# Steps over pairs of tiles in a decoder trunk with retrieved experts

## The chip, the core and the metric

One core of a Trainium2 chip runs the whole program. The metric is the device time of one execution in microseconds (us). All data are float32. TensorE (PE) multiplies matrices, VectorE (DVE) and ScalarE (ACT) do elementwise work, GpSimd (POOL) issues indexed DMAs, SyncE (SP) issues the others; all DMAs run on the core's 16 DMA engines.

## What is computed

x has 512 rows of 1024, in four tiles of 128 rows. There are two layers; a norm ends the trunk. Cut from the reference:

```
for l in range(DEPTH):                                   # 2
    h = rms_norm(x, attn_norm_g[l])
    x = x + hybrid_mixer(h, w_in[l], ...)                # 6 forgetting, 4 latent, 6 stick-breaking heads
    h = rms_norm(x, ffn_norm_g[l])
    x = x + peer_ffn(h, w_query[l], keys1[l], keys2[l], u[l], v[l])
return rms_norm(x, final_norm_g)

# hybrid_mixer: proj = h @ w_in; causal attention over the rows up to the block's; rms_norm; y @ w_out
# peer_ffn, for each row of h:
    q = (xt @ w_query).reshape(t, 8, 256)                # scores of q against 2 x 128 keys
    best, pos = lax.top_k(cand_score, 16)                # 16 experts for each of 8 heads: 128 experts
    act = jnp.einsum('cd,chkd->chk', xi, u[ids])         # a dot with 128 gathered rows of u
    a = jax.nn.gelu(act) * g
    return jnp.einsum('chk,chkd->cd', a, v[ids])         # a sum of 128 gathered rows of v
```

A tile thus needs 256 indexed DMAs of 128 rows of 4 KB: 128 from u, 128 from v.

## The kernel before

The work is written out by hand for each engine. A step n is one tile of one layer (STEPS = 8, tile n % 4), and all five engines walk through the steps in order. **A step** has a mixer (norm, projections fq, fk, fv, cc, kf, sq, sk, sv; then cum, ncT, cqT, qup, kvup for the latent heads), attention over BLOCKS_SEEN(n) = n % 4 + 1 blocks of 128 rows (16 heads, `attention`), the output projection (`output`: y, its norm, yT, wo0 to wo2, which are added to x_all, then the norm into h_dot), and routing (`routing`: queries wq0 to wq5, key scores in two halves g = 0 and 1, top 16 and the ids by DVE, L1148 to L1201). At its end stand the gates, the norm of the next tile (L971) and the transposed ids (`crossed`, L1241).

**Weights.** A step reads 16 blocks of weights, [128, 8 x 384] or [128, 8 x 256], through w_ring with two slots (SP, `weights`); block i + 2 is loaded when PE has used block i (pa_full). PE uses a block in cols_T (L473, 8 x 3 matmuls of 128 columns) or rows_of (L484, 8 matmuls of 384 columns).

**Experts.** The rows of tile m = n - 1 are handled within step n. They go through `ring`, 16 slots of [128, 1024]: POOL issues four indexed DMAs a group (L419 for u, L438 for v), 32 groups of u and then 32 of v, each group when the group four before it has been used (s_dot or s_mm). DVE multiplies a u row with acc and reduces it (L1230, `dot_rows`, a CUSTOM and a READ_ACCUMULATOR instruction each); ACT has copied h_dot into acc before. After 128 dots ACT takes gelu (`weigh`), DVE multiplies with the gates (L1221), PE transposes (coT), ACT writes the coefficients into spread, and PE sums v rows into acc (L678, `sum_rows`), which DVE adds to x_all (L1235).

**What sets the order.** Each engine calls `rows(n, label)` at 32 places of a step (POINTS), and tables say which groups stand there: 32 groups of dots at the 10 places norm to head3, 32 groups of sums at the 21 places head7 to last:

```
U_POINTS = POINTS.index("head3") + 1
V_FIRST = POINTS.index("head7")
U_AT = [[g for g in range(GROUPS) if g * U_POINTS // GROUPS == i] if i < U_POINTS else [] for i in range(len(POINTS))]
```

An engine works strictly in that order: dots wait for their rows, and what stands behind them waits too. After step 7 the rows of tile 7 come alone (the tail), and the last norms.

Of the kernel before, what the change touches and what calls it, by code (L numbers as in the profile page):

```python
# [129 lines left out]
class Places:  # L130
# [5 lines left out]
    def next(self, label):  # L136
        assert POINTS[self.i % len(POINTS)] == label, (POINTS[self.i % len(POINTS)], label)
        self.i += 1
        return (self.i - 1) % len(POINTS)


class Ring:
# [15 lines left out]
    def done(self, n, label):

        i = self.labels.index(label)  # L160
        return n * self.per[self.by[i]] + self.by[:i].count(self.by[i]) + 1

    def before(self, n, label):

        i = self.labels.index(label) - self.bufs
        return None if i < 0 else (self.by[i], self.done(n, self.labels[i]))


PA = Ring(2, [("fq", "a"), ("fk", "a"), ("fv", "a"), ("cc", "v"), ("kf", "v"), ("sq", "a"), ("sk", "a"),
              ("sv", "a"), ("cum", "v"), ("qup", "v"), ("kvup", "a")]  # L170
          + [(f"s{i}", "v") for i in range(HEADS)] + [(f"wo{i}", "v") for i in range(3)]
          + [(f"wq{i}", "a") for i in range(6)])
PB = Ring(2, [("hT0", "v"), ("hT1", "v"), ("ncT", "v"), ("cqT", "v"), ("qTm", "a"), ("kTm", "a")]
          + [(f"p{i}", "a") for i in range(6)] + [("coT", "a")] + [(f"p{i}", "a") for i in range(6, HEADS)]
          + [("yT0", "v"), ("yT1", "v"), ("gT0", "a"), ("gT1", "a")])
PY = Ring(1, [("y", "v"), ("ks0", "a"), ("ks1", "a"), ("ct", "v")])

PY_FULL = 3

DVE_LINKS = 97  # L180
ACT_LINKS = 20
# [3 lines left out]
def trunk(nc, x_d, w_blocks, w_in_kf, fgate_b, attn_gT, lat_gT, out_gT, ffn_g, final_g, w_uq, w_ukv, keys_T, u_d, v_d, consts_d, out_d):  # L185
    with ExitStack() as ctx:
# [9 lines left out]
        h = sb("h", [P, D])  # L196
        hT = sb("hT", [P, KC, P])
        h_dot = sb("h_dot", [P, D])
# [6 lines left out]
        qT_fox = sb("qT_fox", [P, FH // 2, P])  # L205
        qT_sb = sb("qT_sb", [P, SH // 2, P])
        qT_mla = sb("qT_mla", [MD, MH, P])
# [15 lines left out]
        fl = sb("fl", [P, 4, FH])  # L223
        stat = sb("stat", [P, 32])
# [6 lines left out]
        best = sb("best", [P, PH, TOPK])  # L231
        pos = sb("pos", [P, 4, TOPK], U32)
        gsum = sb("gsum", [P, 2, PH])
        ids = sb("ids", [P, PICKS], U32)
        ids_T = sb("ids_T", [P, PICKS], U32)
        gates = sb("gates", [P, PICKS])
        ids_f = sb("ids_f", [P, PICKS])
        layer_off = sb("layer_off", [P, DEPTH])
        stage_u = sb("stage_u", [P, PICKS], U32)
        stage_v = sb("stage_v", [P, PICKS], U32)  # L240
# [24 lines left out]
        qT_peer = scr[:, 4:6, :].rearrange("p a (b k) -> p (a b) k", k=P)  # L265
# [48 lines left out]
        s_stage_u = sem("s_stage_u")  # L314
        s_stage_v = sem("s_stage_v")
# [24 lines left out]
        def _(sp):  # L340
# [13 lines left out]
            def layer_loads(l):  # L354
                load(w_uq_sb[:], w_uq[l].rearrange("(c p) n -> p c n", p=P))
                load(w_ukv_sb[:], w_ukv[l])
                load(keys_sb[:], keys_T[:, l])
                load(ffn_gain[:], ffn_g[l:l + 1, :].to_broadcast([P, D]))

            def weights(n):  # L360
                layer = n // TILES
                for i, (m, c, w) in enumerate(BLOCKS):

                    if i == WSLOTS and FIRST(n):
                        other_loads()
                    if i == WSLOTS and isinstance(n, int) and n == TILES:
                        sp.wait_ge(pa_full, PA.full(n - 1, "kvup"))
                        sp.wait_ge(py_full, PY_FULL * n)
                        sp.wait_ge(s_h, 4 * n)
                        layer_loads(1)  # L370
                    if i >= WSLOTS:
                        sp.wait_ge(pa_full, PA.full(n, BLOCK_FILLS[i - WSLOTS]))
                    elif not FIRST(n):
                        sp.wait_ge(pa_full, PA.full(n - 1, BLOCK_FILLS[i - WSLOTS]))
# [9 lines left out]
            for n in range(STEPS):  # L384
                weights(n)

            sp.wait_ge(s_ids, 2 * STEPS)
            sp.dma_start(ffn_gain[:], final_g.unsqueeze(0).to_broadcast([P, D])).then_inc(s_load, 16)
# [6 lines left out]
        LAYER_LOADS = 16 * 4  # L395
# [3 lines left out]
        def _(pool):  # L399
# [5 lines left out]
            def rows_of_u(m, i):  # L405

                if i % (GROUPS // 2) == 0:
                    k = i // (GROUPS // 2)
                    pool.wait_ge(s_ids, 2 * m + k + 1)
                    pool.wait_ge(s_dot, m * PICKS + (k + 1) * HALF)  # L410
                    nc.gpsimd.tensor_copy(stage_u[:, k * HALF:(k + 1) * HALF], ids[:, k * HALF:(k + 1) * HALF]  # L411
                                          ).then_inc(s_stage_u, 1)
                    pool.wait_ge(s_stage_u, 2 * m + k + 1)
# [4 lines left out]
                for j in range(G):  # L418
                    pool.indirect_dma_start(  # L419
                        out=ring[:, u_slot(i, j), :], out_offset=None, in_=u_d,  # L420
                        in_offset=bass.IndirectOffsetOnAxis(ap=stage_u[:, i * G + j:i * G + j + 1], axis=0)
                        ).then_inc(s_row[u_slot(i, j)], 16)

            def rows_of_v(m, i):

                if i % (GROUPS // 2) == 0:
                    k = i // (GROUPS // 2)
                    pool.wait_ge(s_idT, m + 1)
                    pool.wait_ge(s_mm, m * GROUPS + (k + 1) * (GROUPS // 2))
# [20 lines left out]
        def _(pe):  # L450
# [6 lines left out]
            def transposes(n, label, srcs, rows=P):  # L457
                fill(n, PB, "pb", pb_free, label)
                for i, s in enumerate(srcs):
                    mm = nc.tensor.transpose(pb[0:rows, PB.slot(label), i * P:(i + 1) * P], s, ident)  # L460
                return mm

            def weights(n, i):
                pe.wait_ge(s_w[i % WSLOTS], (n * (NB // WSLOTS) + i // WSLOTS + 1) * 16)

            def cols_T(n, i, label):
# [4 lines left out]
                for j in range(w // P):  # L471
                    for c in range(KC):
                        mm = nc.tensor.matmul(pa[:, PA.slot(label), j * P:(j + 1) * P],  # L473
                                              block_of(i)[:, c, j * P:(j + 1) * P], hT[:, c, :],
# [3 lines left out]
            def rows_of(n, i, label):  # L478
# [4 lines left out]
                for c in range(KC):  # L483
                    mm = nc.tensor.matmul(pa[:, PA.slot(label), 0:w], hT[:, c, :], block_of(i)[:, c, :],  # L484
# [3 lines left out]
            def mixer(n):  # L488
                tile, layer = n % TILES, n // TILES

                pe.wait_ge(s_h, 4 * n + 1)
                for j in range(2):
                    transposes(n, f"hT{j}", [h[:, (4 * j + i) * P:(4 * j + i + 1) * P] for i in range(4)]
                               ).then_inc(pb_full, 1)
                pe.wait_ge(pb_free["v"], PB.done(n, "hT1"))
# [5 lines left out]
                rows_of(n, 2, "fv")  # L501
                rows(n, "fv")
                rows_of(n, 3, "cc")
                pe.wait_ge(s_wkf, 16 * (n + 1))
                fill(n, PA, "pa", pa_free, "kf")
# [20 lines left out]
                if FIRST(n):  # L526
                    pe.wait_ge(s_load, NLOADS)
# [822 lines left out]
```

## Time and profile before

| | us |
|---|---|
| median of 3 runs | 3293.49 (3287.59 to 3297.42) |
| profiled execution | 3292.73 |
| its span | 3290.7 |
| mean granted TensorE clock | 0.741 |
| DVE busy / POOL / PE / ACT | 2002.5 / 1968.1 / 1866.4 / 354.8 |
| DMA | 1273.85 MB, mean 387 GB/s |
| of it by indexed DMAs (software queue) | 1073.87 MB |

The span runs from the first to the last instruction on record. A busy PE counts matmuls that overlap as one; the share of DMA is the mean of 16 engines.

### The profile page before, as it was taken

The numbers are of one execution on the slowest core, as the hardware profiler recorded it, in microseconds if no ns is written. First come the engines' busy times: TensorE is split into PE (matmuls) and PEld (weight loads), VectorE is DVE, ScalarE is ACT, GpSimd is POOL, SyncE is SP. The second block draws the span as 40 slices with busy tenths as digits, with TensorE's granted clock in tenths as the row PEclk, the third lists the DMA queues.
The fourth block names the chain that finished last, engine by engine and source line by source line (L and its number), as shares of the span: only waits on it lengthen the run. The fifth ranks groups of instructions, "written<-read, shape, count | busy, mean of one in ns | idle before, by whom it ended". The sixth has DMA issues, their size and how long they took to land.

```text
span 3290.7 us, 30622 instructions
## 1 busy us (share of the span) xinstructions
PE 1866.4 (57%) x10529; PEld 1084.7 (33%) x10529; DVE 2002.5 (61%) x4889; ACT 354.8 (11%) x906; POOL 1968.1 (60%) x2096
## 2 busy tenths in 40 slices
PE   7733478537775387741686247853677538760054
PEld 5632225323344144431253222532334324430011
DVE  1397824887268861878329782488726886289800
ACT  1200110002100031000110011000210003100000
POOL 1035675666656566556756567466666656657775
PEclk9766589765897679775798658976589767885567
DMA  6369999999999999999999999999999999999998
GB/s 224 116 237 413 410 404 405 412 412 377 411 405 412 412 382 412 410 414 410 409 393 412 412 409 396 395 412 412 378 408 403 412 412 383 403 402 391 410 410 346
DMA packets 318074, 1273.85 MB, mean 387 GB/s; under 512 B 35809, under 2 KB 37601, under 8 KB 301537
## 3 DMA queue, kind: packets, MB, share of 16 engines
q0 software_dynamic: 294912, 1073.87, 82.3%
q1 hardware_dynamic: 23008, 198.03, 14.8%
q8 instruction: 85, 1.39, 0.2%
q14 instruction: 69, 0.56, 0.0%
HBM read 1269.66 MB, written 2.10 MB: 386 GB/s over the span
## 4 chain that ended last, share of the span: by engine, by line
DVE 33%; DMA 26%; PE 17%; POOL 14%; issue 6%; ACT 2%; DVEq 0%; POOLq 0%; ACTq 0%
DMA ring<-in_u_dram,stage_u 17%; DVE ring L1230 16%; POOL ring L438 9%; DMA ring<-in_v_dram,stage_v 6%; POOL ring L419 6%; PE acc L678 5%; PE pa L473 4%; PE pa L484 3%; DMA w_ring<-in_w_blocks_dram 2%; PE pb L460 2%; DVE top_i L1151 2%; DVE scr L1155 2%; DVE pos L1151 2%; DVE top L1148 2%; DVE scr L1189 1%
## 5 line engine op out<-in xcount | busy, mean ns | idle before, releaser
L438 POOL DMA_INDIRECT ring<-in_v_dram,stage_v x1024 | 984.3, 961 | 560.2 <-issue 282.8
L1230 DVE CUSTOM_DVE_ANT_0 ring<-ring,acc 128x1024 f32<-128x1024 f32 x1024 | 1208.4, 1219 | 181.7 <-DMA ring<-in_u_dram,stage_u 144.9
L419 POOL DMA_INDIRECT ring<-in_u_dram,stage_u x1024 | 965.1, 943 | 566.1 <-DVE dots L1230 296.5
L678 PE MATMUL acc<-ring,spread 128*32 128x512 f32 x4096 | 626.2, 746 | 314.8 <-DMA ring<-in_v_dram,stage_v 314.6
L473 PE MATMUL pa<-hT,w_ring 128*128 128x128 f32 x3584 | 448.1, 289 | 209.8 <-DVE scr L992 195.5
L473 PEld LDWEIGHTS pa<-hT,w_ring 128*128 128x128 f32 x3584 | 436.9, 204 | 244.8 <-issue 222.1
L678 PEld LDWEIGHTS acc<-ring,spread 128*32 128x32 f32 x4096 | 140.0, 125 | 698.0 <-issue 694.1
L484 PE MATMUL pa<-w_ring,hT 128*128 128x384 f32 (+1 forms) x768 | 284.7, 535 | 109.9 <-DMA w_ring<-in_w_blocks_dram 56.8
L484 PEld LDWEIGHTS pa<-w_ring,hT 128*128 128x128 f32 x768 | 166.2, 221 | 226.8 <-issue 91.0
L1148 DVE MAX8 top<-scr 128x8 f32<-128x128 f32 x256 | 52.7, 279 | 241.2 <-ACTq L862 240.6
L460 PE MATMUL pb<-consts,scr 128*128 128x128 f32 (+1 forms) x408 | 103.0, 375 | 87.8 <-DVEq L1043 81.1
L460 PE MATMUL pb<-consts,c_cur 128*6 128x128 f32 x8 | 2.9, 364 | 238.6 <-DVE c_cur L1016 238.6
L558 PE MATMUL pa<-kT_fox,qT_fox 64*128 64x128 f32 (+3 forms) x96 | 68.2, 812 | 107.3 <-DVE nmax L1058 100.6
L460 PEld LDWEIGHTS pb<-consts,scr 128*128 128x128 f32 (+1 forms) x408 | 62.9, 182 | 197.9 <-DVEq L1043 92.4
L1131 DVE TENSOR_TENSOR x_all<-x_all,pa 128x384 f32<-128x384 f32 (+1 forms) x24 | 12.2, 510 | 178.2 <-PE pa L484 178.2
L1235 DVE TENSOR_TENSOR x_all<-x_all,acc 128x1024 f32<-128x1024 f32 x8 | 9.7, 1215 | 160.3 <-PE acc L678 160.3
L411 POOL COPY stage_u<-ids 128x64 uint32<-128x64 uint32 x16 | 3.9, 245 | 172.0 <-DVE ids L1201 171.9
L1065 DVE SCALAR_TENSOR_TENSOR scr<-scr 128x128 f32<-128x128 f32 (+3 forms) x48 | 23.7, 493 | 132.2 <-PE pb L460 129.4
L707 PE MATMUL pb<-consts,gel 128*128 128x128 f32 x1 | 0.5, 475 | 163.5 <-DVE gel L1221 163.5
L809 ACT COPY scr<-pb 128x128 f32<-128x128 f32 (+3 forms) x128 | 53.9, 421 | 338.2 <-PE pb L460 338.2
L1230 DVE DVE_READ_ACCUMULATOR2_ANT dots<- 128x1 f32 x1024 | 84.7, 83 | 0.0
L460 PEld LDWEIGHTS pb<-consts,c_cur 128*6 128x6 f32 x8 | 0.7, 84 | 239.3 <-DVE c_cur L1016 239.3
(151 smaller groups left out, 1779.6 us busy)
## 6 DMA issues: line engine op xcount, KB each, us to landing
w_ring<-in_w_blocks_dram SPq DMA_DIRECT2D x104, 1536.0 KB, 9.2
w_ring<-in_w_blocks_dram SPq DMA_DIRECT2D x24, 1024.0 KB, 8.5
ring<-in_u_dram,stage_u POOLq DMA_INDIRECT x1024, 15.1
ring<-in_v_dram,stage_v POOLq DMA_INDIRECT x1024, 11.2
x_all<-in_x_dram SPq DMA_DIRECT2D x4, 512.0 KB, 13.2
out_dram<-x_all SPq DMA_DIRECT2D x4, 512.0 KB, 6.6
w_kf<-in_w_in_kf_dram SPq DMA_DIRECT2D x8, 152.0 KB, 10.7
ffn_gain<-in_ffn_g_dram SPq DMA_DIRECT2D x2, 512.0 KB, 12.4
```

What stands on the lines that cost most here:

```text
L419: pool.indirect_dma_start(out=ring[:, u_slot(i, j), :], out_offset=None, in_=u_d, in_offset=bass.IndirectOffsetOnAxis(ap=stage_u[:, i * G ...
L438: pool.indirect_dma_start(out=ring[:, v_slot(i, j), :], out_offset=None, in_=v_d, in_offset=bass.IndirectOffsetOnAxis(ap=stage_v[:, i * G ...
L460: mm = nc.tensor.transpose(pb[0:rows, PB.slot(label), i * P:(i + 1) * P], s, ident)
L473: mm = nc.tensor.matmul(pa[:, PA.slot(label), j * P:(j + 1) * P], block_of(i)[:, c, j * P:(j + 1) * P], hT[:, c, :], start=(c == 0), stop= ...
L484: mm = nc.tensor.matmul(pa[:, PA.slot(label), 0:w], hT[:, c, :], block_of(i)[:, c, :], start=(c == 0), stop=(c == KC - 1))
L558: nc.tensor.matmul(o, qT_fox[r, i // 2, :], kT_fox[r, i // 2, 0:w], start=True, stop=False)
L678: mm = nc.tensor.matmul(acc[j * QUAD:(j + 1) * QUAD, c * 512:c * 512 + 512], spread[:, q % 2, j, first:first + QUAD], ring[:, v_slot(i, j) ...
L809: nc.scalar.copy(pt[:, i % 2, 0:w], pb[:, PB.slot(f"p{i}"), 0:w]).then_inc(pb_free["a"], 1)
L1148: ins = nc.vector.max(v[:, a:b], s)
L1151: ins = nc.vector.max_index(i[:, a:b], v[:, a:b], s)
L1155: ins = nc.vector.match_replace(out=s, in_to_replace=v[:, a:b], in_values=s, imm_value=GONE)
L1230: nc.vector.tensor_tensor_reduce(row, row, acc[:], 1.0, 0.0, ALU.mult, ALU.add, dots[:, i * G + j:i * G + j + 1]).then_inc(s_dot, 1)
```

## The change

Steps are now the five entries of PLAN: tiles 0 and 1 alone, then (2, 3), (4, 5), (6, 7). In a pair's step every weight block is loaded once and PE uses it for both tiles; the mixers' projections run pairwise, attention is done for one tile (t = 0) and then the other (t = 1), wo and the queries pairwise, and DVE does routing in the order half 0 of both tiles, half 1 of both. Places have a tile number where there are two (head5.1, g0a0). Buffers that two tiles need at once are doubled (hT, qT, lat, stat, best, ids, gates); h now lies in scr; stage_u and stage_v are gone (POOL reads ids and ids_T, two of each); h_dot is gone: DVE writes acc itself from x_all, a stored scale and ffn_gain (open_acc), which is loaded on its own semaphore.

The rows of experts have stretches of their own: PHASES gives for each tile m the first and last place of its dots, the place of gelu, and the first and last place of its sums. In the order of time: dots of 0 from norm to head14 of step 1, its sums from wo of step 1 to sv of step 2; dots of 1 from cum0 to head14.0 of step 2, sums from head1.1 to last; dots of 2 from norm to kvup1 of step 3, sums from head5.0 to y0; dots of 3 from z0 to head14.1, sums from wo to last; 4 and 5 in step 4 as 2 and 3 in step 3. Tiles 6 and 7 (TAIL) come after the last step.

```
-POINTS = (["norm", "fk", "fv", "cc", "sk", "sv", "cum", "kvup"]
-          + [f"head{i}" for i in HEAD_POINTS] + ["y", "z", "wo", "ffn"]
-          + ["g0a", "g0b", "g0c", "g0d", "g1a", "g1b", "g1c", "g1d", "last"])
...
+PLAN = [(0,), (1,), (2, 3), (4, 5), (6, 7)]
...
+PHASES = {
...
+    1: ((2, "cum0"), (2, "head14.0"), (2, "head15.0"), (2, "head1.1"), (2, "last")),
+    2: ((3, "norm"), (3, "kvup1"), (3, "kvup1"), (3, "head5.0"), (3, "y0")),
...
+}
+TAIL = [m for m in range(STEPS) if m not in PHASES]
...
                     if i >= WSLOTS:
-                        sp.wait_ge(pa_full, PA.full(n, BLOCK_FILLS[i - WSLOTS]))
+                        sp.wait_ge(pa_full, PA.full(ts[-1], BLOCK_FILLS[i - WSLOTS]))
...
-                cols_T(n, 0, "fq")
-                rows(n, "norm")
-                cols_T(n, 1, "fk")
-                rows(n, "fk")
...
+                for n in ts:
+                    pe.wait_ge(pb_free["v"], PB.done(n, "hT1"))
+                    cols_T(n, 0, "fq")
+                rows("norm")
+                for n in ts:
+                    cols_T(n, 1, "fk")
+                rows("fk")
...
+            def output(ts):
                 for j in range(3):
-                    rows_of(n, 7 + j, f"wo{j}")
...
+                    for n in ts:
+                        pe.wait_ge(pb_free["v"], PB.done(n, "yT1"))
+                        rows_of(n, 7 + j, f"wo{j}")
+                rows("wo")
...
+            def open_acc(m):
+
+                nc.vector.scalar_tensor_tensor(
+                    out=acc[:], in0=x_all[:, m % TILES, :], scalar=ffn_scale[:, m:m + 1], in1=ffn_gain[:],
+                    op0=ALU.mult, op1=ALU.mult).then_inc(s_hot, 1)
+                dve.wait_ge(s_hot, m + 1)
...
+                for g in range(2):
+                    for t, n in enumerate(ts):
+                        routing(t, n, g)
```

The order on the engines, at the places that matter. First PE at the start of step 1 of the kernel before: the transposes of h, the projections (pa<-hT,w_ring and pa<-w_ring,hT), with no sums among them.

```order
77 L460 MATMUL pb<-consts,h 128x128 x8
78 L473 MATMUL pa<-hT,w_ring 128x128 x48
79 L484 MATMUL pa<-w_ring,hT 128x384 x16
80 L507 MATMUL pa<-w_kf,hT 128x38 x8
81 L473 MATMUL pa<-hT,w_ring 128x128 x48
82 L484 MATMUL pa<-w_ring,hT 128x384 x8
```

The five rows of projections are 7 blocks of weights and kf.

PE at the start of step 2 of the changed kernel (tiles 2 and 3): each block is used twice (x48 for one block), and the last 11 groups of sums of tile 0 (L752, 8 matmuls a group) stand between.

```order
164 L522 MATMUL pb<-consts,scr 128x128 x16
165 L535 MATMUL pa<-hT,w_ring 128x128 x48
166 L752 MATMUL acc<-ring,spread 32x512 x16
167 L535 MATMUL pa<-hT,w_ring 128x128 x48
168 L752 MATMUL acc<-ring,spread 32x512 x16
169 L546 MATMUL pa<-w_ring,hT 128x384 x16
170 L752 MATMUL acc<-ring,spread 32x512 x16
171 L546 MATMUL pa<-w_ring,hT 128x384 x8
172 L572 MATMUL pa<-w_kf,hT 128x38 x8
```

Sums moved into the mixer, and the matmuls of the second tile stand behind those of the first.

DVE there, in the changed kernel: from the norm of tile 3 to the opening of acc for tile 1 there is no dot. Before, dots stood at every place of a mixer.

```order
582 L1095 TENSOR_TENSOR hT<-pb,gT_attn 128x512 x2
583 L1111 COPY scr<-pa 128x384
...
605 L1359 TENSOR_TENSOR x_all<-x_all,acc 128x1024
606 L1138 COPY c_cur<-pa 128x6
607 L1139 COPY c_all<-pa 128x6
608 L1141 TENSOR_SCALAR ncT<-pb 6x128
609 L1144 TENSOR_TENSOR scr<-pb,gT_lat 128x384
610 L1342 SCALAR_TENSOR_TENSOR acc<-x_all,ffn_scale,ffn_gain 128x1024
```

The dots of a tile moved behind the pair's projections; add (L1359) and opening of acc now both stand in a mixer.

PE from the last head of step 1 to its first sums in the changed kernel: the transposed coefficients, yT, wo, and only then a group. Before, sums stood at every place from head7 on, y and z too.

```order
141 L653 MATMUL yp<-v_sb,scr 128x64 x4
142 L522 MATMUL pb<-consts,gel 128x128
143 L522 MATMUL pb<-consts,scr 128x128 x8
144 L546 MATMUL pa<-w_ring,hT 128x384 x16
145 L546 MATMUL pa<-w_ring,hT 128x256 x8
146 L752 MATMUL acc<-ring,spread 32x512 x16
```

The coefficients' transpose moved from head 5 to behind the last head, and the first sums from head 7 to behind wo.

## Rows read from the trace of the kernel before

**Rows 1.** The page: its span, DMA in 40 slices, bytes of the queues.
```profile
span 3290.7 us, 30622 instructions
...
DMA  6369999999999999999999999999999999999998
GB/s 224 116 237 413 410 404 405 412 412 377 411 405 412 412 382 412 410 414 410 409 393 412 412 409 396 395 412 412 378 408 403 412 412 383 403 402 391 410 410 346
...
q0 software_dynamic: 294912, 1073.87, 82.3%
q1 hardware_dynamic: 23008, 198.03, 14.8%
```

**Rows 2.** Stretches: from:to, us; busy (x) of PE, PEld, DVE, ACT, POOL; PEclk, DMA, GB/s.
```profile
0.00:216.00 216.00, 131.26 (x732) 107.48 (x732) 88.08 (x352) 35.20 (x109) 26.35 (x33) 0.79 0.49 184
216.00:405.00 189.00, 78.46 (x337) 56.13 (x338) 161.04 (x297) 12.07 (x35) 116.72 (x127) 0.63 0.96 385
...
1385.00:1579.00 194.00, 70.88 (x325) 54.04 (x325) 161.68 (x297) 12.16 (x37) 119.75 (x130) 0.63 1.02 411
1579.00:1777.00 198.00, 141.69 (x919) 71.32 (x919) 78.39 (x314) 24.07 (x75) 124.33 (x132) 0.88 1.01 403
```

**Rows 3.** Timeline, tail and first norm: start us, us, engine, line, operation [idle before].
```profile
216.48 0.75 DVE L971 TENSOR_SCALAR h<-x_all,stat 128x1024 f32<-128x1024 f32 x1
...
2953.59 0.75 DVE L971 TENSOR_SCALAR h<-x_all,stat 128x1024 f32<-128x1024 f32 x1
...
3263.93 1.92 PE L678 MATMUL acc<-ring,spread 128*32 128x512 f32 x16 [1.91 <-DMA ring<-in_v_dram,stage_v]
...
3269.05 3.21 PE L678 MATMUL acc<-ring,spread 128*32 128x512 f32 x16 [3.20 <-DMA ring<-in_v_dram,stage_v]
...
3282.48 1.22 DVE L1235 TENSOR_TENSOR x_all<-x_all,acc 128x1024 f32<-128x1024 f32 x1 [160.34 <-PE acc L678]
```

**Rows 4.** The page's DMA issues: queue, count, KB each, us to landing.
```profile
w_ring<-in_w_blocks_dram SPq DMA_DIRECT2D x104, 1536.0 KB, 9.2
w_ring<-in_w_blocks_dram SPq DMA_DIRECT2D x24, 1024.0 KB, 8.5
```

**Rows 5.** Stretches again, for L1230 (dots, DVE) and L678 (sums, PE and PEld) alone.
```profile
1385.00:1579.00 194.00, 151.90 (x256) 0.63 1.02 411
...
1188.00:1385.00 197.00, 73.61 (x512) 16.57 (x512) 0.89 1.00 400
```

**Rows 6.** Groups of instructions of DVE in 996 to 1188: busy us, mean ns, idle before.
```profile
L1230 DVE CUSTOM_DVE_ANT_0 ring<-ring,acc 128x1024 f32<-128x1024 f32 x128 | 151.0, 1219 | 25.0 <-DMA ring<-in_u_dram,stage_u 20.2 <-ACT kT_mla L779 2.3 <-DVE fl L995 0.2
```

**Rows 7.** Stretches of step 0, without experts, columns as in rows 2.
```profile
14.00:62.00 48.00, 43.99 (x268) 36.63 (x268) 4.80 (x16) 4.37 (x15) 0.00 (x0) 1.00 0.70 256
62.00:97.00 35.00, 28.73 (x105) 21.26 (x104) 13.68 (x57) 14.52 (x55) 0.00 (x0) 0.61 0.12 46
97.00:127.00 30.00, 20.64 (x64) 13.31 (x64) 8.38 (x23) 3.68 (x14) 0.00 (x0) 0.71 0.20 70
127.00:154.00 27.00, 21.22 (x157) 20.44 (x158) 2.15 (x7) 5.21 (x11) 0.00 (x0) 0.87 0.54 207
154.00:183.00 29.00, 16.23 (x141) 15.66 (x139) 28.07 (x118) 1.83 (x5) 0.00 (x0) 0.88 0.48 176
183.00:216.00 33.00, 0.45 (x1) 0.18 (x1) 30.27 (x129) 2.76 (x8) 15.49 (x17) 0.50 0.67 254
```

**Rows 8.** Stretches with heads 5 to 15 of tiles 1 and 3, columns as rows 2.
```profile
405.00:460.00 55.00, 42.98 (x258) 18.39 (x257) 16.27 (x41) 15.67 (x44) 37.49 (x39) 0.82 1.02 402
...
1188.00:1245.00 57.00, 47.42 (x326) 24.46 (x324) 27.07 (x41) 23.51 (x45) 37.00 (x39) 0.96 0.95 370
```

**Rows 9.** Timeline of PE in step 0: wo (L484), queries of one half (L473).
```profile
110.11 16.51 PE L484 MATMUL pa<-w_ring,hT 128*128 128x384 f32 x48 [0.78 <-DVE hT L1121]
...
133.40 16.86 PE L473 MATMUL pa<-hT,w_ring 128*128 128x128 f32 x128 [0.67 <-ACT hT L845]
```

**Rows 10.** Waits in 1188 to 1245: who waited for whom, us, times, longest.
```profile
DVE gel L1221 <- ACT gel L896: 3.0, 1, 3.0
```

More of the change, by code:

```diff
@@ L173 @@
[L173 to L181, printed above, removed]
+        i = self.index[n, label] - self.bufs
+        return None if i < 0 else (self.fills[i][2], self.done(*self.fills[i][:2]))
@@ L182 @@
+PY_FULL = numbered([(n, x) for n, x, _ in PY.fills if x != "y"])
 LOG_EXP = "natural_log_exp_and_others"
@@ L383, in _ @@
             sp.dma_start(gT_attn[:], attn_gT).then_inc(s_first, 16)
[L384 to L388, printed above, removed]
+            for s, ts in enumerate(PLAN):
+                weights(s, ts)
+            sp.wait_ge(s_hot, STEPS)
+            gain(final_g.unsqueeze(0))
             for t in range(TILES):
@@ L842, in routing, with output @@
-            def routing(n):
-                for j in range(2):
-                    take(n, PB, pb_full, f"gT{j}")
-                    nc.scalar.copy(hT[:, 4 * j:4 * j + 4, :].rearrange("p a n -> p (a n)"), pb[:, PB.slot(f"gT{j}"), :]
-                                   ).then_inc(pb_free["a"], 1)
+                rsqrt(NORM_NO[n, "y"], stat[:, t, 16:19], stat[:, t, 20:23])
+                places(f"y{t}")
+                places(f"z{t}")
+            def output(ts):
+                places("wo")
+                for t, n in enumerate(ts):
+                    act.wait_ge(pa_free["v"], PA.done(n, "wo2"))
+                    squares(x_all[:, n % TILES, :], stat[:, t, 0:1], junk).then_inc(s_ss, 1)
+                    act.wait_ge(s_ss, NORM_NO[n, "ffn"])
+                for t, n in enumerate(ts):
+                    rsqrt(NORM_NO[n, "ffn"], stat[:, t, 4:5], stat[:, t, 8:9])
@@ L848, in queries, with routing @@
+            def routing(ts):
+                for t, n in enumerate(ts):
+                    for j in range(2):
+                        take(n, PB, pb_full, f"gT{j}")
+                        nc.scalar.copy(hT[:, t, 4 * j:4 * j + 4, :].rearrange("p a n -> p (a n)"),
+                                       pb[:, PB.slot(n, f"gT{j}"), :]).then_inc(pb_free["a"], 1)
+                places("ffn")
                 def queries(i):
                     w = BLOCKS[10 + i][2]
-                    take(n, PA, pa_full, f"wq{i}")
@@ new lines, in mixer @@
+                rows("norm")
+                rows("fk")
+                rows("fv")
+                for t, n in enumerate(ts):
+                    take(n, PA, pa_full, "cc")
+                    nc.vector.tensor_copy(lat[t], pa[:, PA.slot(n, "cc"), 0:QR + KR]).then_inc(pa_free["v"], 1)
+                    take(n, PA, pa_full, "kf")
+                    nc.vector.tensor_copy(k_rope[:, t, :], pa[:, PA.slot(n, "kf"), 0:ROPE])
+                    nc.vector.tensor_tensor(fl[:, t, 0, :], pa[:, PA.slot(n, "kf"), ROPE:ROPE + FH],
+                                            gate_b[:, layer, :], ALU.add).then_inc(pa_free["v"], 1)
+                    dve.wait_ge(pa_free["v"], PA.done(n, "kf"))
+                    dve.sem_inc(s_fz, 1)
@@ L1256, in _ @@
             dve.sem_inc(s_dot, PICKS)
-            dve.sem_inc(s_acc_free, 1)
-            def step(n):
-                mixer(n)
-                attention(n)
-                output(n)
-                routing(n)
-                rows(n, "g1d")
-                rows(n, "last")
-                hand_over(n)
-                assert links[0] == DVE_LINKS, links
-                links[0] = 0
-                norm(n + 1)
-                if not FIRST(n):
-                    add_experts(n - 1)
-                crossed(n)
@@ L1295, in _ @@
+            for m in TAIL:
+                for i in range(GROUPS):
+                    dot_rows(m, i)
+                weights(m)
+                if m == STEPS - 1:
+                    for t in range(TILES - 1):
+                        final_norm(t)
+                add_experts(m)
             final_norm(TILES - 1)
```

1123 lines of the change are left out of this document (603 added, 520 removed), and 4 rows, old and new, of the table PHASES.

## Prediction

> **What bounds the kernel now.** I read the 40 slices first [rows 1]: from the fourth slice on the 16 DMA engines are 90% busy or more, and all but a few slices move 390 to 414 GB/s. Then two kinds of stretch, taken apart [rows 2]: in one DVE takes dots of expert rows of u (1385 to 1579, 411 GB/s), in the other PE sums expert rows of v (1579 to 1777, 403 GB/s). The first 216 us, before tile 0 has routed, run at 184 GB/s. From 216.48, when h of tile 1 is written, to 2953.59, after the last tile, are seven steps of 391.0 us [rows 3]. One moves 256 rows of 0.524 MB (134.2 MB) and 23.6 MB of weights [rows 4], 158 MB, 383 us at 412 GB/s; so only 8 us of a step are not transfer. That DVE is not the bound shows in the dots of a step: 151.9 us busy of 194 [rows 5], and of 25.0 us of idle time before them 20.2 were ended by the row that landed [rows 6]. Bytes bound the kernel, as long as there is always a free slot of the ring to fill.
>
> Prices from this: a row costs 0.524 MB / 412 GB/s = 1.27 us of DMA; a group of four v rows 5.1 us (sums start at 3263.93 and 3269.05 [rows 3]); DVE needs 151.9/128 = 1.19 us for a dot, PE 73.6/32 = 2.3 us for a group's sums [rows 5].
>
> **What it removes.** Three of eight passes over the weights: 39 blocks of 1.573 MB and 9 of 1.049 MB [rows 4], 70.8 MB, 172 us of DMA at 412 GB/s. The two copies of indices on POOL and ACT's copy into acc go (DVE writes acc, 1.3 us a tile, in place of ACT); these are small and I take them as nothing, since POOL waits for slots anyway.
>
> The Trainium skill, "DMA: Bandwidth & Descriptors", section Bandwidth, has 341 GB/s for a transfer of 1 MB; by that estimate the removed bytes were worth 208 us. The half-megabyte gathers here ran at 411 GB/s [rows 2], so the measurement decides and 172 stands.
>
> **What it costs.** The ring holds 16 rows. DMA stays busy only while DVE or PE keeps freeing slots, and in the new order there are stretches in program order where neither touches a row. After the last dot only the last group of v rows and the latency are still to come, some 7 us; then DMA has nothing but weights. And a pair's mixer, attention and routing come one behind the other, so a stretch that carries few rows takes as long as the computing does. I go through the places and take for each stretch the longer of its DMA work and its computing.
>
> Computing, from step 0, which has no experts [rows 7]: mixer up to sv 48 us with PE busy 44.0 at full clock; rest of the mixer and 14 heads 35; last head to last wo block 30; to the first keys 27; the first half of routing 29 with DVE busy 28.1, the second with the norm 33. Attention over four blocks with a group of sums at most heads: 57 us for heads 5 to 15, with DVE busy 27.1; over two blocks 16.3 [rows 8]. For a second tile in the same block PE pays its matmuls again: wo 16.5 us, queries for one half 16.9 us [rows 9].
>
> Start, to h of tile 1: 216.5, unchanged.
>
> Step 1 (tile 1). *u rows of tile 0 to head 14*: DMA 128 rows 163 + 7 weight blocks 27 = 190; DVE 151.9 + 9.6 (161.0 - 151.4, mixer and first heads [rows 2]) + 15 = 177 and waits: 195. *Head 14 to wo*: no row is touched: 30 + 3 (the wait for gelu [rows 10]) + a few at half clock: 36, in the old order 0. *wo to last*: 21 of 32 groups of v, 4 of them there already: 17 x 5.1 = 87 + 7 to 8 weight blocks 27 = 114. Sum 345.
>
> Step 2 (tiles 2, 3). *Mixer to sv with the last 11 groups*: PE 2 x 44 = 88, and 11 x 1.9 = 21: 108 (DMA 83). *u rows of tile 1 from cum0 to head 14 of tile 2*: DVE 151.9 + 2 x 3.6 for the mixers' ends + 25 for heads over three blocks = 184, and 16 us of waits that no dot covers: 200 (DMA 163). *Head 14 to the first sum*, at head 1 of tile 3: 20. *Attention over four blocks*, one group a place: 62. *y1 to the keys*: y 15, wo 16.5 + 12, ffn 9, queries 2 x 16.9, keys 3, sums 9: 98. *Routing*: four halves of 29 = 117, 8 us in which DVE waits for the queries of both tiles behind the first half, 5 for norm: 130. Sum 618, for 301 rows and weights that need 440 us of DMA. This is the heart of the forecast: 178 us idle on the resource that binds.
>
> Step 3 (tiles 4, 5; experts 2 and 3): 512 rows at 1.28 = 655, weights 57: 712, where DMA is kept busy. Idle on top: from the last dot of expert 2 (kvup1) to the first sum at head 5, 9; y0 to z0, 7; the dots from z0 to head 14 of the second tile, 151.9 + 20 + 10 = 182 against 163, 19; head 14 to wo with both tiles' wo, 33 + 14 less 14 for rows and two blocks on their way, 33; the end of routing, 10. Sum 790. Step 4 has attention over three and four blocks: 11 more in the dots' stretch and 4 in the hole, 805. The two old steps took 782.
>
> Tail: experts 6 and 7 both behind the last routing; one took 328.9 from 2953.59 to the end of its sums at 3282.48, then 8 to the end [rows 3]: 2 x 328 + 8 = 664. That costs no bytes, but the overlap with computing is gone: before, one expert stood there.
>
> Sum: 216.5 + 345 + 618 + 790 + 805 + 664 = 3438.5. The profiled execution took 3292.73 for its span of 3290.7, so 2 more: 3440. It lies 0.8 below the median, which changes nothing. Check: 1203 MB at 412 GB/s are 2920 us, so I claim 520 us without transfer; the same sum for the kernel before gives 3290.7 - 3092 = 199, some 120 of them ahead of tile 0's routing in both.
>
> Ends: step 2 can be 560 (PE well ahead of DVE, heads at the pace of rows 8's DVE time) to 650; steps 3 and 4 each 745 (only the holes head 14 to wo remain) to 850 (rival C); the tail 655 to 670. Nothing here is a gain beyond the 172.
>
> **Rivals.** *A, the bytes decide* (ends faster): DMA works ahead through the holes and the rate stays 403 GB/s; then 70.8 MB / 403 = 176 us go, 3292.7 - 176 = 3117. The point from which the kernel is faster at all: idle added in steps 1 to 4 below 172 us. For it speaks the digit 9 of every slice today; against it that step 2 alone must be done in under about 440 + 20 us, with DVE work of 151.9 for dots and over 200 for two tiles, and PE's 108 before the first dot, in a row. The Trainium skill, "Perfetto Trace Analysis", section Roofline, calls a kernel below the ridge memory-bound, where fewer bytes are less time; the same section says that with both rates low one is bound by latency. *B, holes half as long*: the computing overlaps better than I add, step 2 at 565, steps 3 and 4 at 752 and 760, step 1 at 338, tail 658: 3290 + 2; a little above that, 3290 to 3360. Speaks for it that PE and ACT run ahead in their own order; against, that in these stretches one engine after the other is the chain. *C, PE's mixer becomes late*: in stretches of dots the granted clock was 0.63 [rows 2]; with two tiles' mixers at the half level PE needs 2 x 88 = 176 us to sv, where DVE has only 98 us of dots (19 groups) before it must have the result: up to 60 us more in steps 3 and 4 each, 3530 to 3560. Against: dense matmuls of step 0 had 1.00 [rows 7]. *D, the change doesn't do what it says*: the order has 80 loads of blocks in place of 128, so no.
>
> **Chances.** The forecast (3370 to 3510) 0.68; B 0.15, of which 0.04 within 0.3% of now; C 0.10; A 0.07. About 0.3%, some 10 us, is what a measurement can tell from no change. Slower 0.89, same 0.04, faster 0.07. The range for 8 in 10, 3340 to 3540, takes in most of B and the lower part of C.
>
> **What would show it.** Loads of weight blocks 80, bytes 1203 MB. In the slices GB/s well below 400 from about 670 to 1180 us; U rows of expert 1 with DVE idle ended by ACT or PE, not by DMA; DVE's routing of tiles 2 and 3 a block of about 125 us; a hole of 25 to 50 us without DMA ahead of each wo in steps 1, 3 and 4; h of tile 2 written near 562, of tile 4 near 1180, of tile 6 near 1970; a tail of 664. Wrong would be: a rate of 400 kept through step 2, or h of tile 4 before 1100.

## The result, and the profile after

The changed kernel takes 3423.2 us (median of 4 runs, 3418.5 to 3423.8), against 3290.6 for the kernel before beside it: a ratio of 1.0397 (taken over all the runs, not from the two medians), 95% interval 1.0376 to 1.0417, so 4% slower. The forecast was 3440, range 3340 to 3540. The profiled execution took 3423.8 for a span of 3421.5.

The page of the changed kernel, DMA in 40 slices and the queues' bytes; rows 1 are its counterpart.

```profile
span 3421.5 us, 30484 instructions
...
DMA  5369989999577599999978999799968999999998
GB/s 216 138 252 412 361 358 381 344 369 381 183 290 309 221 413 410 367 409 390 409 275 344 372 400 411 300 409 380 405 216 326 402 398 409 409 409 409 410 410 352
...
q0 software_dynamic: 294912, 1073.87, 79.8%
q1 hardware_dynamic: 15664, 126.78, 9.6%
```

The bytes are gone (198.0 to 126.8 MB on the hardware queue), and so is the unbroken row of nines: slices 11 to 14, 855 to 1197 us, move 183 to 309 GB/s, and single slices fall to 275, 300 and 216 later. In the kernel before no slice after the third is under 346.

Three issues of the page after, the loads of weights (count, KB each, us to landing) and of the rows of u (count, us to landing), beside rows 4:

```profile
w_ring<-in_w_blocks_dram SPq DMA_DIRECT2D x65, 1536.0 KB, 8.4
ring<-in_u_dram,ids POOLq DMA_INDIRECT x1024, 9.9
...
w_ring<-in_w_blocks_dram SPq DMA_DIRECT2D x15, 1024.0 KB, 5.0
```

80 blocks in place of 128, as the order said; and a row of u lands 9.9 us after its issue where it took 15.1 in the kernel before, which fits a shorter queue ahead of it.

The steps, by the timeline of DVE after: h written for tile 1, 2, 4 and 6, acc opened for tile 6, the last add (start us, us, line, operation). Rows 3 answer to them.

```profile
215.60 0.75 DVE L1087 TENSOR_SCALAR scr<-x_all,stat 128x1024 f32<-128x1024 f32 x1
...
563.00 0.85 DVE L1087 TENSOR_SCALAR scr<-x_all,stat 128x1024 f32<-128x1024 f32 x1
...
1168.39 0.75 DVE L1087 TENSOR_SCALAR scr<-x_all,stat 128x1024 f32<-128x1024 f32 x1
...
1948.53 0.75 DVE L1087 TENSOR_SCALAR scr<-x_all,stat 128x1024 f32<-128x1024 f32 x1
...
2758.02 1.29 DVE L1342 SCALAR_TENSOR_TENSOR acc<-x_all,ffn_scale,ffn_gain 128x1024 f32<-128x1024 f32 x1 [0.16 <-DVE ids_T L1365]
...
3413.24 1.22 DVE L1359 TENSOR_TENSOR x_all<-x_all,acc 128x1024 f32<-128x1024 f32 x1 [156.33 <-PE acc L752]
```

| stretch | before | forecast | after |
|---|---|---|---|
| to h of tile 1 | 216.5 | 216.5 | 215.6 |
| step 1 (tile 1) | 386.1 | 345 | 347.4 |
| tiles 2, 3 | 782.5 | 618 | 605.4 |
| tiles 4, 5 | 783.6 | 790 | 780.1 |
| tiles 6, 7 | 784.9 | 805 | 809.5 |
| tail | 337.1 | 664 | 663.5 |

Each row is a difference of two such starts (782.5 is two single steps, 391.2 each). Steps 1 and 2 won 216 us, since one tile's experts less are handled in them, and one pass over the weights less; at 412 GB/s those bytes are 383 us, so 167 of them were lost. The rows of that tile come back in the tail with 326. The two pair steps behind them, in which two passes over the weights (115 us of DMA) are saved, together cost 21 more than four single steps: 136 us lost there.

Where DMA stood still, stretch by stretch of the changed kernel (from:to, us; busy (x) of PE, PEld, DVE, ACT, POOL; PEclk, DMA, GB/s):

```profile
410.00:443.00 33.00, 22.64 (x76) 15.24 (x76) 10.04 (x26) 7.91 (x20) 4.29 (x4) 0.68 0.42 144
443.00:563.00 120.00, 85.50 (x634) 46.03 (x633) 61.12 (x255) 10.66 (x25) 77.80 (x80) 0.89 1.02 411
563.00:672.00 109.00, 104.09 (x714) 74.92 (x715) 13.72 (x42) 9.92 (x34) 44.27 (x48) 0.97 0.90 347
672.00:850.00 178.00, 72.84 (x199) 43.38 (x197) 170.69 (x323) 23.68 (x56) 120.28 (x126) 0.51 0.97 370
850.00:885.00 35.00, 25.70 (x57) 12.20 (x57) 12.85 (x31) 11.51 (x27) 4.50 (x4) 0.50 0.26 100
885.00:948.00 63.00, 60.15 (x362) 29.38 (x364) 27.67 (x42) 24.11 (x47) 34.41 (x35) 0.89 0.75 269
948.00:1041.00 93.00, 82.63 (x523) 58.76 (x516) 12.97 (x36) 12.27 (x30) 31.90 (x33) 0.93 0.76 284
1041.00:1168.00 127.00, 71.56 (x544) 43.04 (x543) 115.37 (x487) 8.30 (x19) 57.30 (x60) 0.79 0.75 295
...
1181.00:1369.00 188.00, 100.66 (x555) 78.42 (x554) 159.99 (x308) 12.78 (x39) 115.48 (x124) 0.73 0.99 393
...
1549.00:1710.00 161.00, 41.72 (x122) 27.03 (x121) 159.97 (x300) 15.98 (x48) 116.03 (x123) 0.50 1.01 399
1710.00:1755.00 45.00, 35.33 (x125) 24.22 (x129) 11.88 (x30) 9.05 (x22) 5.34 (x5) 0.80 0.44 170
1755.00:1948.00 193.00, 140.41 (x1105) 83.52 (x1097) 120.02 (x502) 16.35 (x38) 120.58 (x126) 0.90 0.96 377
...
2515.00:2564.00 49.00, 38.34 (x141) 27.51 (x145) 14.35 (x30) 10.38 (x22) 3.86 (x4) 0.77 0.34 122
```

Read each row's last number against 412. Step 2 is the six rows from 563 to 1168. In it one engine after the other is nearly full: PE 104.1 of 109 in the pair's projections, DVE 170.7 of 178 in the dots, PE 60.2 of 63 in the second tile's attention, PE 82.6 of 93 up to the keys, DVE 115.4 of 127 in routing. None of them is over 70% busy for the whole step, and DMA is at no time short of speed; it lacks free slots. POOL, which issues the rows, waits for PE to use them. Its longest wait in step 2 (563 to 1168), then in two whole steps of the kernel before (603 to 1385): who waited for whom, us, times, longest.

```profile
POOL ring L500 <- PE acc L752: 161.2, 18, 33.7
...
POOL ring L438 <- PE acc L678: 76.9, 20, 10.6
```

The dots of tile 1 (672 to 850) do not wait for rows to land, as most of the idle time in rows 6 did: busy us, mean ns, idle before.

```profile
L1354 DVE CUSTOM_DVE_ANT_0 ring<-ring,acc 128x1024 f32<-128x1024 f32 x128 | 147.2, 1215 | 4.7 <-ACT kT_mla L874 4.7
```

In the rows of stretches above, length times (1 - GB/s / 412), summed over the six of step 2, is 149 us of idle DMA. The gaps from the last dot to the first sum behind wo are the rows at 410, 1710 and 2515: 144, 170 and 122 GB/s, some 21, 26 and 34 us idle.

### The profile page after: what moved, and what is told of

It is laid out like the page before. It is cut to its first block, busy times and chain, and to the rows that moved or that the text cites. A ratio compares the mean times of both kernels' runs of the same rounds, so it can differ in the third digit from the quotient of the medians.

```text
span 3421.5 us, 30484 instructions
## 1 busy us (share of the span) xinstructions
PE 1878.7 (55%) x10528; PEld 1085.3 (32%) x10528; DVE 1989.7 (58%) x4904; ACT 347.1 (10%) x897; POOL 1958.0 (57%) x2064
## 4 chain that ended last, share of the span: by engine, by line
DVE 35%; PE 25%; POOL 15%; DMA 15%; issue 7%; ACT 2%; DVEq 0%; POOLq 0%; ACTq 0%
DVE ring L1354 22%; POOL ring L500 10%; DMA ring<-in_v_dram,ids_T 9%; PE pa L535 7%; DMA ring<-in_u_dram,ids 6%; PE acc L752 5%; PE pa L546 5%; POOL ring L486 5%; PE pb L522 3%; DVE top_i L1273 1%; DVE scr L1277 1%; PE yp L653 1%; DVE pos L1273 1%; DVE top L1270 1%; PE pa L628 1%
## 5 line engine op out<-in xcount | busy, mean ns | idle before, releaser
L500 POOL DMA_INDIRECT ring<-in_v_dram,ids_T x1024 | 978.9, 956 | 726.6 <-PE acc L752 417.6
L486 POOL DMA_INDIRECT ring<-in_u_dram,ids x1024 | 968.3, 946 | 713.2 <-issue 281.8
L752 PE MATMUL acc<-ring,spread 128*32 128x512 f32 x4096 | 653.5, 773 | 394.0 <-DMA ring<-in_v_dram,ids_T 394.0
L535 PE MATMUL pa<-hT,w_ring 128*128 128x128 f32 x3584 | 426.2, 282 | 15.3 <-ACT qT L852 10.3
L752 PEld LDWEIGHTS acc<-ring,spread 128*32 128x32 f32 x4096 | 143.0, 127 | 836.2 <-issue 829.2
L522 PE MATMUL pb<-consts,scr 128*128 128x128 f32 (+1 forms) x600 | 151.6, 393 | 403.4 <-ACT scr L898 232.8
L546 PE MATMUL pa<-w_ring,hT 128*128 128x384 f32 (+1 forms) x768 | 255.3, 494 | 46.1 <-DVE scr L1111 33.0
L522 PEld LDWEIGHTS pb<-consts,scr 128*128 128x128 f32 (+1 forms) x600 | 99.7, 195 | 516.8 <-ACT scr L898 256.9
L1359 DVE TENSOR_TENSOR x_all<-x_all,acc 128x1024 f32<-128x1024 f32 x8 | 9.8, 1220 | 416.3 <-PE acc L752 416.2
L628 PE MATMUL pa<-kT_fox,qT 64*128 64x128 f32 (+3 forms) x96 | 67.5, 804 | 67.4 <-DVE nmax L1179 63.2
L1179 DVE CUSTOM_DVE_ANT_0 scr<-pa,consts 128x128 f32<-128x128 f32 (+3 forms) x80 | 37.5, 488 | 102.6 <-PE pa L629 57.9
L636 PE MATMUL pa<-kT_sb,qT 64*128 64x128 f32 (+3 forms) x96 | 56.8, 685 | 54.3 <-DVE nmax L1179 31.6
```

Of the source, the lines that this page charges most:

```text
L486: pool.indirect_dma_start(out=ring[:, u_slot(i, j), :], out_offset=None, in_=u_d, in_offset=bass.IndirectOffsetOnAxis(ap=ids[:, m % 2, i * ...
L500: pool.indirect_dma_start(out=ring[:, v_slot(i, j), :], out_offset=None, in_=v_d, in_offset=bass.IndirectOffsetOnAxis(ap=ids_T[:, m % 2, i ...
L522: mm = nc.tensor.transpose(pb[0:rows, PB.slot(n, label), i * P:(i + 1) * P], s, ident)
L535: mm = nc.tensor.matmul(pa[:, PA.slot(n, label), j * P:(j + 1) * P], block_of(i)[:, c, j * P:(j + 1) * P], hT[:, WHERE[n][1], c, :], start ...
L546: mm = nc.tensor.matmul(pa[:, PA.slot(n, label), 0:w], hT[:, WHERE[n][1], c, :], block_of(i)[:, c, :], start=(c == 0), stop=(c == KC - 1))
L628: nc.tensor.matmul(o, qT_fox[t][r, i // 2, :], kT_fox[r, i // 2, 0:w], start=True, stop=False)
```

## The experiments

The theory: the saving of bytes is real, and it is lost because the new stretches leave DMA without free slots, above all in step 2, which has two tiles of computing and little more than one tile's rows, and in the gaps ahead of wo. Rivals: bytes were not what bound the old order; the rewritten parts (h in scr, DVE opening acc, POOL reading ids) cost; bytes still bind the new order.

**before_thin: were the bytes worth 172 us?** The kernel before, most of the bytes of three passes left out, so that steps 3, 5 and 7 compute with stale weights.

```
-                    sp.dma_start(w_ring[:, i % WSLOTS, 0:KC * w],
+                    u = w // 2 if n in (3, 5, 7) else KC * w
+                    sp.dma_start(w_ring[:, i % WSLOTS, 0:u],
                                  w_blocks[bass.ds(layer, 1), BLOCK_AT[i]:BLOCK_AT[i + 1]]
-                                 .rearrange("l (p n) -> p (l n)", p=P)).then_inc(s_w[i % WSLOTS], 16)
+                                 .rearrange("l (p n) -> p (l n)", p=P)[:, 0:u]).then_inc(s_w[i % WSLOTS], 16)
```

> The kernel before, with the bytes of three of its eight weight passes taken out: in steps 3, 5 and 7 each block's load brings a sixteenth or less of its columns (0.1 MB), so those steps compute with stale weights. Places, waits and matmuls stay. Theory (the old order is bound by bytes, and the 172 us are real): a thinned step goes from 391 to some 338 us, the time from 3290 to 3120 to 3145. Rival (the weight loads are hidden in the old order, so the saving never was there): within 20 us of 3290.

Measured: 3197.8 us, ratio 0.9713 (0.9683 to 0.9743). The hardware queue moved 131.7 MB in place of 198.0, so 66.4 MB went, 161 us at 412 GB/s; 98 us were won, between theory and rival. Step 3 of the kernel before, from its start to the last dot and from there to its end, then the same in before_thin (columns as above):

```profile
996.00:1185.00 189.00, 93.05 (x350) 60.57 (x350) 162.04 (x294) 12.03 (x31) 118.69 (x129) 0.63 1.02 411
1185.00:1385.00 200.00, 156.57 (x1038) 84.15 (x1038) 95.48 (x315) 38.50 (x80) 126.67 (x132) 0.89 1.00 400
...
996.00:1160.00 164.00, 86.82 (x350) 56.60 (x350) 159.02 (x295) 12.03 (x31) 116.18 (x126) 0.65 1.00 394
1160.00:1366.00 206.00, 162.46 (x1038) 88.12 (x1038) 95.16 (x316) 38.39 (x80) 130.54 (x135) 0.84 0.93 361
```

The stretch with dots went from 189 to 164 us, near the 27 us of seven blocks; DVE is then busy for 159. The stretch with sums did not shorten (200 to 206), although DMA fell to 361 GB/s. Step 7, which attends over four blocks too, shows the same (190 to 163, and 202 to 202). In step 5, whose tile attends over two blocks and not four, the stretch with sums did shorten, from 203 to 193. So with four blocks computing sets the time of the sums as soon as bytes do not: a pass is worth about 33 us and not the 54 that its removed bytes take, even where no place moves. Part of the saving was not to be had in the old places either.

**singles: do the rewritten parts cost?** The changed code with one tile a step and the old places.

```
-PLAN = [(0,), (1,), (2, 3), (4, 5), (6, 7)]
+PLAN = [(n,) for n in range(STEPS)]
...
+    0: ((1, "norm"), (1, "head3.0"), (1, "head3.0"), (1, "head7.0"), (1, "last")),
...
```

> The changed kernel's code (buffers, h in scr, DVE writing acc, POOL reading ids itself) with eight steps of one tile and the old places: dots norm to head3, sums head7 to last. Theory (pairing and the new stretches cost, not the rewritten buffers): 3280 to 3300, ratio to the kernel before 0.997 to 1.003, steps of 390 to 392. Rival (the rewritten parts slow the kernel, for example DVE's opening of acc): 3330 or more, each step longer by 5 or more.

Measured: 3288.6 us, ratio 0.9979 (0.9967 to 0.9991). The rewrite costs nothing; it is 0.2% faster than the kernel before. The whole loss comes with the pairs and the new places.

**thin_step2 and thin_step34: where do bytes bind the new order?** The changed kernel, blocks thinned in the same way for step 2, and for steps 3 and 4 (again stale weights).

```
+                    u = w // 2 if s == 2 else KC * w          # thin_step34: s in (3, 4)
```

> The changed kernel with the weight blocks of step 2 alone thinned to a sixteenth or less (stale weights from then on in tiles 2 and 3); 57 us of DMA go. Theory (step 2, 605 us for rows and weights that need 440, is bound by its chain of computing): within 10 us of 3423; step 2 600 to 606. Rival (bytes still bind everywhere): 3366 to 3375.

> The changed kernel with the blocks of steps 3 and 4 thinned in the same way; 114 us of DMA go. Theory (these steps are bound by bytes outside the holes ahead of wo and the handovers): the dots' stretch from norm to kvup1 has seven blocks, 27 us, and the stretch wo to last about eight, 28 us, but the latter is near its computing: each step 30 to 50 us shorter, 3325 to 3365. Rival (computing binds there as well): over 3400; rival (bytes bind all of it): 3310.

Measured: 3418.5 (ratio 1.0383, 1.0351 to 1.0415) and 3391.4 (1.0301, 1.0269 to 1.0332). DVE wrote h of tile 2 and of tile 4 in thin_step2 at:

```profile
556.52 0.92 DVE L1088 TENSOR_SCALAR scr<-x_all,stat 128x1024 f32<-128x1024 f32 x1
...
1160.67 0.75 DVE L1088 TENSOR_SCALAR scr<-x_all,stat 128x1024 f32<-128x1024 f32 x1
```

Step 2 took 604.2 us with hardly any bytes of weights and 605.4 with all of them: bytes do not bind it, and its chain of computing does, as forecast. The few us that the whole won lie in step 1, whose end loads the first two blocks of step 2. For steps 3 and 4 the time fell by 32 us of the 107 that the removed 44.2 MB take at 412 GB/s, less than the 58 to 98 that I had expected. Their stretches in thin_step34, dots of tile 2, then wo to last:

```profile
1182.00:1357.00 175.00, 101.45 (x555) 78.91 (x554) 157.74 (x309) 12.90 (x39) 115.80 (x124) 0.73 0.94 364
1742.00:1933.00 191.00, 141.45 (x1107) 83.81 (x1106) 120.83 (x505) 16.34 (x38) 119.35 (x124) 0.90 0.87 334
```

188 became 175, where DVE's 158 then stand in the way; wo to last went only from 193 to 191, at 334 GB/s: wo to the end of a pair's routing is bound by computing. Fewer bytes of weights could bring the changed kernel little more.

**exp0_early: can other places mend step 2?** Table alone: tile 0's expert rows wholly in step 1; tile 1's dots from the first place of step 2, beside PE's projections.

```
-    0: ((1, "norm"), (1, "head14.0"), (1, "head15.0"), (1, "wo"), (2, "sv")),
-    1: ((2, "cum0"), (2, "head14.0"), (2, "head15.0"), (2, "head1.1"), (2, "last")),
+    0: ((1, "norm"), (1, "head3.0"), (1, "head3.0"), (1, "head7.0"), (1, "last")),
+    1: ((2, "norm"), (2, "head7.0"), (2, "head7.0"), (2, "head9.1"), (2, "last")),
```

> The changed kernel, its table of stretches changed for tiles 0 and 1 alone: expert rows of tile 0 wholly in step 1 as in the old order (dots norm to head3, sums head7 to last), those of tile 1 from norm to head7.0 of step 2 (so that DVE has dots while PE does the pair's projections) and its sums from head9.1 to last. Theory (step 2 is a chain of computing, and dots laid beside PE's projections shorten it): step 1 390 us in place of 347, step 2 510 to 540 in place of 605, total 3380 to 3405. Rival (the chain of step 2 is the same wherever dots stand): step 2 stays near 600, total 3455 to 3465. Rival (bytes bind): no change, 3423.

Measured: 3403.0, ratio 1.0332 (1.0311 to 1.0352). Steps 1 and 2:

```profile
217.00:603.00 386.00, 227.47 (x1292) 132.52 (x1292) 246.05 (x610) 41.05 (x112) 240.81 (x252) 0.75 0.99 396
603.00:1148.00 545.00, 408.71 (x2214) 266.73 (x2214) 354.10 (x961) 89.17 (x210) 247.99 (x261) 0.76 0.77 302
```

Step 2 fell from 605 to 545 and step 1 grew from 347 to 386, 22 us less over both. The table changes two things at once, so the 60 us are not all due to the dots: the last 11 groups of sums of tile 0 went from step 2 to step 1 as well. And 545 us at 302 GB/s still leave DMA idle for a quarter of the step, more than half of that in a hole of the table's own making, from the last dot of tile 1 (at head 7) to its first sum (at head 9 of the second tile):

```profile
801.00:895.00 94.00, 83.08 (x243) 49.90 (x247) 33.88 (x73) 34.00 (x77) 4.27 (x5) 0.53 0.12 47
```

That is 83 us of idle DMA. No table was run that puts rows there, so whether a better one mends the loss of a first pair is open; the two that were run do not.

**dots_to_z: are the gaps ahead of wo a loss?** Table alone: dots of tiles 0, 3 and 5 reach to z.

```
-    3: ((3, "z0"), (3, "head14.1"), (3, "head15.1"), (3, "wo"), (3, "last")),
+    3: ((3, "z0"), (3, "z1"), (3, "z1"), (3, "wo"), (3, "last")),
```

> The changed kernel, its table changed for tiles 0, 3 and 5: their dots reach to place z (z0 in step 1, z1 in steps 3 and 4) in place of head14, gelu stands there, sums begin at wo as before. Theory (the time from the last dot to the first sum is DMA idle, 33, 45 and 49 us, and the part of it with last heads, y and yT can be covered by dots): these three gaps shrink to 16 to 30 us each, total 3375 to 3410. Rival (the gaps cost nothing, since something else is late by as much): within 5 us of 3423.

Measured: 3406.0, ratio 1.0338 (1.0313 to 1.0363), 17 us faster than the changed kernel. Dots of tile 3 and the gap behind them:

```profile
1545.00:1720.00 175.00, 57.31 (x171) 37.89 (x171) 169.01 (x323) 20.59 (x63) 116.96 (x124) 0.52 0.97 376
1720.00:1742.00 22.00, 20.57 (x81) 13.68 (x83) 3.09 (x7) 3.91 (x7) 4.06 (x5) 1.00 0.80 292
```

The gap went from 45 to 22 us, the stretch of dots from 161 to 175: of 23 us a step some 9 are won, since DVE now does the work of y and its norm between dots (169.0 busy of 175). The gap of step 1 shrank from 33 to 18 us, that of step 4 from 49 to 22. The gaps did cost, but less than their length: together they shrank by 65 us and the kernel by 17.

**one_pair and two_pairs: what does a pair cost, and when?** Single steps in the old places, with one pair (6, 7), and with two, (4, 5) and (6, 7). The first pair's step has the places of exp0_early's step 2.

```
+PLAN = [(0,), (1,), (2,), (3,), (4,), (5,), (6, 7)]
...
+    5: ((6, "norm"), (6, "head7.0"), (6, "head7.0"), (6, "head9.1"), (6, "last")),
```

> The changed code with tiles 0 to 5 one a step in the old places and one pair (6, 7): dots of tile 5 norm to head7.0, sums head9.1 to last, tiles 6 and 7 in the tail. One weight pass less than before, 23.6 MB or 57 us of DMA. Theory (what a pair costs is paid once, where a step of two tiles has the rows of one tile only: 385 us of DMA against a chain of 510 to 540, and one more tile alone in the tail, 328 us): 216 + 5 x 391 + 525 + 664 = 3360, range 3340 to 3380. Rival (fewer bytes, less time): 3235.

> Tiles 0 to 3 one a step in the old places, pairs (4, 5) and (6, 7): step 4 has the rows of tile 3 alone, as step 2 in exp0_early, step 5 has tiles 4 and 5 as in the changed kernel. Two weight passes fewer than before (47 MB), one more than in the changed kernel. Theory (a first pair with one expert costs 540 and leaves one tile more in the tail; a later pair, 780 to 810, is no faster than two single steps, 783): 216 + 3 x 391 + 545 + 808 + 664 = 3406, the same as exp0_early with three pairs (3403), and about 30 above one_pair (3379). Rival (each further pair gives back its 57 us of bytes): 3379 - 57 = 3322.

Measured: 3379.3, ratio 1.0266 (1.0247 to 1.0285), and 3370.1, ratio 1.0240 (1.0223 to 1.0257). The pair's step of one_pair, then the two of two_pairs:

```profile
2172.00:2712.00 540.00, 400.74 (x2215) 262.06 (x2215) 357.18 (x959) 87.88 (x206) 246.58 (x258) 0.77 0.76 296
```

```profile
1389.00:1897.00 508.00, 339.54 (x2023) 231.71 (x2023) 330.62 (x962) 70.81 (x212) 248.22 (x262) 0.78 0.83 326
1897.00:2707.00 810.00, 500.88 (x2729) 288.60 (x2729) 506.88 (x1221) 92.56 (x216) 488.72 (x512) 0.73 0.90 354
```

One pair, with one pass fewer, costs 88 us: step 6 takes 540 us at 296 GB/s where the rows and weights need some 385, and the tail has one tile more. The hole between dots and sums is in it again, 88 us (2370 to 2458) at 51 GB/s, so 88 us is the price of a pair with this table. Of two_pairs I had expected 3406. Its first pair step took 508 us, not 545: tiles 4 and 5 attend over one and two blocks, tiles 2 and 3 over three and four. The trace bears this out. Dots and sums take as long as in exp0_early (188 and 252 us against 189 and 253), and the hole, in which the heads of both tiles stand, is 36 us shorter (58 against 94):

```profile
1587.00:1645.00 58.00, 44.69 (x135) 30.03 (x135) 20.87 (x75) 23.11 (x76) 6.36 (x7) 0.50 0.23 92
```

The second pair step, 810, is like the changed kernel's. The second pair gives back 9 us of the 57 that its bytes are worth at 412 GB/s.

**both_tables: do the two repairs add?** The tables of exp0_early and dots_to_z (tiles 3 and 5) at once.

```
+    0: ((1, "norm"), (1, "head3.0"), (1, "head3.0"), (1, "head7.0"), (1, "last")),
+    1: ((2, "norm"), (2, "head7.0"), (2, "head7.0"), (2, "head9.1"), (2, "last")),
...
+    3: ((3, "z0"), (3, "z1"), (3, "z1"), (3, "wo"), (3, "last")),
```

> Both table changes at once for pairs (2,3), (4,5), (6,7): expert rows of tile 0 wholly in step 1 and those of tile 1 from norm to head7.0 and head9.1 to last of step 2; dots of tiles 3 and 5 up to z1. Theory (holes of DMA in different steps, so the gains add): 3403 less the 6 and 10 us that steps 3 and 4 gave, 3385 to 3392. Rival (they cover the same loss): 3400 or more. Neither theory has it below the kernel before.

Measured: 3382.3, ratio 1.0273 (1.0252 to 1.0294): 41 us better than the changed kernel, where the two alone had 20 and 17, and still 90 behind the kernel before. Its step 2 (542 us at 304 GB/s) has the hole of exp0_early, 92 us from the last dot to the first sum.

## Why the prediction was right, and where it was not

The direction, the size and the place were right: forecast 3440, measured 3423. Point by point.

**The sum by steps** held within 13 us for every step (table above), and its center, step 2, was forecast 618 and took 605; thin_step2 shows that bytes of weights do not set it. One term of step 2 was added up wrong, without effect: four halves of routing are 4 x 29 = 116 and not 117.

**Inside the steps** terms were off that partly cancelled, which is luck and not foresight. The dots of step 2 took 177 us, not 200: the waits of attention and of the mixers' ends lay beside dots more than I had taken. The hole behind them took 35, not 20. There PE works at the lower clock:

```profile
865.18 1.97 PE L522 MATMUL pb<-consts,scr 128*128 128x128 f32 x8 [5.97 <-DVE scr L1230]
867.08 2.07 PE L628 MATMUL pa<-kT_fox,qT 64*128 64x512 f32 x2
869.08 2.07 PE L629 MATMUL pa<-ncT,consts 6*128 6x512 f32 x2
...
885.17 3.64 PE L752 MATMUL acc<-ring,spread 128*32 128x512 f32 x16
```

A pair of 512-column passes takes 2.0 us here, in a stretch with a granted clock of 0.50; I had priced the first heads by step 0, whose heads have one block. The same was missed in step 4, from kvup1 to head 5: forecast 9 us of idle, and the 25 us from 2150 to 2175, for a tile with three blocks, ran at 167 GB/s and a granted clock of 0.50, some 15 of idle. The dots from z0 to head14.1 of step 3 took 161 us and not 182, again since the waits lay beside dots, and at 399 GB/s they were near DMA's pace.

**The bound of the kernel before** was the step that failed: "only 8 us of a step are not transfer", so "Bytes bound the kernel". The rate was right and the conclusion half right. before_thin showed that in the stretches with sums of steps 3 and 7 computing was late by as much as the bytes, so three passes, all but a sixteenth of their bytes, were worth 98 us and not 161. Rival A with its 3117 supposes more than even the old places gave without a new hole, 3198. The forecast itself stood on stretch times and didn't need the 172.

**Rival B** asked for shorter holes; with both tables changed the time is 3382, still above B's 3290 to 3360, with the hole of 92 us left in it. **Rival C**, a late mixer: the stretch norm to kvup1 took 188 us in step 3 with a granted clock of 0.73 and DVE 160 busy; of the 60 us more nothing came. **Rival D** is out: 80 loads.

**The tail** was 663.5 for 664.

What remains argued: that in the chain of step 2 no rearrangement gets near 440 us. Two placements were tried (605 and 545), and the second has 83 us of idle DMA in one hole that its table makes; a third table, with rows in that hole, is the rival left untested.

## What to carry to other kernels

A busy share of DMA near 1 in every slice says that bytes bind, but not that they bind alone: take the bytes away, leave the rest, and see what the saving is worth before building on it. When work that feeds the binding resource is batched, look where the batch's computing stands without anything to feed: a batch of two needs a backlog of two. With both tables tried here the first such step left DMA idle for a quarter of its time, and the work put off came back at the end. And savings of a resource count only in those stretches where it is what ends last.

## What the runs showed that I had not expected

In one step of the kernel before, both of whose stretches ran at 400 GB/s or more, taking the weights' bytes away shortened the stretch with dots by 25 us and the one with sums by nothing.

After a long stretch of DVE work, in which PE has little to do, PE's next matmuls run at the lower of its two levels: 850 to 885 has 0.50 throughout (1.2 of 2.4 GHz), although from 865 to 885 PE has no idle time on record; the following 63 us, with sums among the heads, have 0.89. In exp0_early the heads of the second tile run from 839 to 890 with next to no idle time (50.6 busy of 51) and a granted clock of 0.50. In dots_to_z the dense wo matmuls of 1710 to 1740, with transposes and 13.8 us of idle time ahead of them, have 0.58 in their first 5 us and 1.00 after. The Trainium skill, "TensorE: Matmul & The Clock Gate", section "Loop structure matters more than you think", has matmuls back-to-back as the case that stays warm, and a long wait for DMA between every matmul as the one that goes cold. The trace agrees for the wo matmuls and not for the heads, which had next to no idle time from 839 to 890 and stayed at 0.50; what sets them apart no run here shows.
